# Attention's later steps moved behind the scores in the written order of work, and the probabilities' normalisation moved from VectorE to GpSimd

### Which function is being tuned?

```
scores = einsum('bnqhgd,bnkhd->bnhgqk', qb, kb) * scale + bias      # 128 queries x 256 keys per block
scores = where(valid, scores, -1e30)
m      = max(max(scores), sink)
e      = exp(scores - m)
probs  = (e / (sum(e) + exp(sink - m))).astype(v.dtype)
a      = einsum('bnhgqk,bnkhd->bnqhgd', probs, vb) * silu(g_attn)
```

### What was edited?

T and PV are placed later, at 1.9 and 2.7 slots behind S instead of 0.9 and 1.6, and what follows them (turn, AB) with them. The step norm is split. The reciprocal stays on VectorE, at 0.9; the two products are made by GpSimd, at 1.1, with its own wait for the reciprocal, and T now waits for GpSimd. The factor 0.5 goes from the products to AB. The reciprocal waits for the products of two blocks earlier, since `RD` has two buffers. The chunk GA is given 5.6 j + 4.4 instead of 5.6 j + 3.2 in the order of chunks: GA of head pairs 0, 1 and 6 then stands two slots later than before, those of pairs 2, 3, 4 and 7 one, and that of pair 5 stays; the chunks in between come one earlier.

```
+RECIP, NORM, TRANSPOSE, VALUES = 0.9, 1.1, 1.9, 2.7
+GATE = 4.4
...
-            want.append((5.6 * j + 3.2, "GA", j))
+            want.append((5.6 * j + GATE, "GA", j))
...
-                vector.append((t + 0.55, "norm", p, j, i))
-                tensor.append((t + 0.9, "T", p, j, i))
-                scalar.append((t + 1.02, "turn", p, j, i))
-                tensor.append((t + 1.6, "PV", p, j, i))
+                vector.append((t + RECIP, "recip", p, j, i))
+                pool.append((t + NORM, "norm", p, j, i))
+                tensor.append((t + TRANSPOSE, "T", p, j, i))
+                scalar.append((t + TRANSPOSE + 0.12, "turn", p, j, i))
+                tensor.append((t + VALUES, "PV", p, j, i))
                 if i + 1 == P.group_of(i)[1]:
-                    vector.append((t + 1.72, "AB", p, j, P.groups.index(P.group_of(i))))
+                    vector.append((t + VALUES + 0.12, "AB", p, j, P.groups.index(P.group_of(i))))
...
-                pe.wait_ge(*dve_did["norm", p, j, i])
+                pe.wait_ge(*pool_did["norm", p, j, i])
...
-            elif what == "norm":
+            elif what == "recip":
                 i = step[4]
                 b = (k * P.nb + i) % 2
                 dve.wait_ge(*act_did["exp", p, k, i])
+
+                u = k * P.nb + i - 2
+                if u >= 0:
+                    dve.wait_ge(*pool_did["norm", p, u // P.nb, u % P.nb])
+                elif p:
+                    m = passes[p - 1].nb
+                    dve.wait_ge(*pool_did["norm", p - 1, (8 * m + u) // m, (8 * m + u) % m])
                 dve.reciprocal(out=RD[:, b, :], in_=DEN[:, b, :]).then_inc(*dve_did.of(("recip", p, k, i)))
-                after_own()
-                for h in range(2):
-                    probs = SC[:, b, h, :].bitcast(BF16)[:, 0:256]
-                    dve.tensor_scalar(out=probs, in0=probs, scalar1=RD[:, b, h:h + 1], scalar2=0.5, op0=ALU.mult,
-                                      op1=ALU.mult).then_inc(*dve_did.of(("norm", p, k, i) if h else ("norm0", p, k, i)))
...
-                dve.tensor_tensor(out=AB[:, k, lo:hi], in0=bank(B_PV, hi - lo), in1=SG[:, lo:hi],
-                                  op=ALU.mult).then_inc(*dve_did.of(("AB", p, k, step[4])))
+                dve.scalar_tensor_tensor(out=AB[:, k, lo:hi], in0=bank(B_PV, hi - lo), scalar=0.5, in1=SG[:, lo:hi],
+                                         op0=ALU.mult, op1=ALU.mult).then_inc(*dve_did.of(("AB", p, k, step[4])))
...
+            elif what == "norm":
+                p, k, i = step[2:]
+                b = (k * passes[p].nb + i) % 2
+                pool.wait_ge(*dve_did["recip", p, k, i])
+                for h in range(2):
+                    probs = SC[:, b, h, :].bitcast(BF16)[:, 0:256]
+                    pool.tensor_scalar(out=probs, in0=probs, scalar1=RD[:, b, h:h + 1], scalar2=1.0, op0=ALU.mult,
+                                       op1=ALU.mult).then_inc(
+                                           *pool_did.of(("norm", p, k, i) if h else ("norm0", p, k, i)))
```

### What does the profiler show before the change?

How to read it: one execution, slowest core, us unless ns; L and a number is a source line. 1 busy time by engine, 2 the same in 40 slices (tenths; PEclk the granted TensorE clock), 3 DMA queues, 4 the chain that set the end, 5 groups by cost and what they waited for, 6 DMA issues and landing times.

```text
span 3084.1 us, 55195 instructions; the slowest of 8 cores (3062.8 to 3084.1 us)
## 1 busy us (share of the span) xinstructions
PE 2631.9 (85%) x17908; PEld 1437.2 (47%) x17908; DVE 1845.8 (60%) x3630; ACT 1190.7 (39%) x2533; POOL 447.8 (15%) x891
## 2 busy tenths in 40 slices
PE   5888888887779998989899888999889677899993
PEld 3433444344445555555555444455555444455551
DVE  2555566555555666466665667566655655566657
ACT  1433245414433544135541454245541444144422
POOL 1111111111111111111111111111111111111110
PEclk9999999999999999999999999999999989999996
DMA  8997878797787665655657677766557677977662
GB/s 132 166 163 140 144 128 156 125 155 127 136 136 135 107 103 102 115 100 102 106 96 127 103 117 125 132 112 113 100 96 121 115 125 127 152 121 118 116 112 89
DMA packets 157043, 377.36 MB, mean 122 GB/s; under 512 B 19808, under 2 KB 74592, under 8 KB 156768
## 3 DMA queue, kind: packets, MB, share of 16 engines
q0 software_dynamic: 124368, 334.48, 66.8%
q1 hardware_dynamic: 32400, 39.35, 4.2%
HBM read 699.81 MB, written 8.39 MB: 230 GB/s over the span
## 4 chain that ended last, share of the span: by engine, by line
PE 52%; DVE 22%; issue 12%; ACT 7%; DMA 5%; DVEq 1%; POOL 1%; ACTq 0%; SPq 0%; POOLq 0%
PE psum L485 42%; ACT sc L566 5%; DVE sc L748 4%; DVE nm L754 3%; DMA ws<-wO 3%; PE psum L360 3%; DVE sc L764 2%; DMA bt<-bias 2%; DVE x L842 2%; PE psum L348 2%; PE psum L388 2%; PE psum L455 1%; PE psum L376 1%; DVE uw L675 1%; DVE uw L669 1%
## 5 line engine op out<-in xcount | busy, mean ns | idle before, releaser
L485 PE MATMUL psum<-xb,ws 128*128 128x512 bf16 (+2 forms) x10448 | 1861.0, 324 | 0.0
L485 PEld LDWEIGHTS psum<-xb,ws 128*128 128x128 bf16 x10448 | 888.7, 99 | 687.2 <-issue 51.2
L485 PE MATMUL psum<-ab,ws 128*128 128x512 bf16 (+2 forms) x3328 | 545.8, 326 | 39.1 <-DMA ws<-wO 37.9
L566 ACT ACTIVATE sc<-sc,nm 128x257 bf16<-128x257 f32 x608 | 305.6, 505 | 609.2 <-DVE nm L754 608.2
L485 PEld LDWEIGHTS psum<-ab,ws 128*128 128x128 bf16 x3328 | 284.0, 99 | 297.7 <-issue 62.6
L360 PE MATMUL psum<-idb,sc 128*128 128x128 bf16 x1216 | 120.7, 223 | 286.9 <-DVE sc L764 252.8
L856 POOL DMA_DIRECT2D ws<-wA x305 | 161.5, 529 | 1268.5 <-PE psum L485 941.0
L748 DVE TENSOR_TENSOR sc<-psum,bt 128x512 f32<-128x512 f32 x304 | 208.7, 687 | 132.9 <-PE psum L348 132.3
L573 ACT ACTIVATE pt<-psum 128x512 bf16<-128x512 bf16 x304 | 180.8, 595 | 252.2 <-PE psum L360 251.5
L580 ACT ACTIVATE tt<-x 128x640 f32<-128x640 f32 (+2 forms) x135 | 88.3, 654 | 460.1 <-DVE x L779 460.1
L360 PEld LDWEIGHTS psum<-idb,sc 128*128 128x128 bf16 x1216 | 76.7, 98 | 379.7 <-issue 369.8
(11 more groups left out here) (93 smaller groups left out, 2223.2 us busy)
## 6 DMA issues: line engine op xcount, KB each, us to landing
ws<-wA POOLq DMA_DIRECT2D x306, 512.0 KB, 6.2
ws<-wG POOLq DMA_DIRECT2D x144, 512.0 KB, 6.1
ws<-wO POOLq DMA_DIRECT2D x144, 512.0 KB, 6.9
bt<-bias SPq DMA_DIRECT2D x72, 256.0 KB, 5.6
we<-wE POOLq DMA_DIRECT2D x144, 64.0 KB, 5.8
x<-xT SPq DMA_DIRECT2D x32, 256.0 KB, 9.0
outT<-x SPq DMA_DIRECT2D x16, 320.0 KB, 2.2
wp<-wP POOLq DMA_DIRECT2D x36, 128.0 KB, 6.2
```

What stands on the lines that cost most here:

```text
L485: mm = pe.matmul(PS(base + lo, base + hi), lhsT=W[:, dc, :], rhs=src[:, lo:hi], start=(m == 0), stop=(m == DC - 1))
L566: act.activation(out=s.bitcast(BF16)[:, 0:257], in_=s[:, 0:257], func=AF.Exp, bias=NM[:, b, h:h + 1], accum_out=DEN[:, b, h:h + 1]).then_i ...
```

### How long did it take before?

| engine | busy, us | share of the span | instructions |
|---|---|---|---|
| TensorE, matmuls (PE) | 2631.9 | 85% | 17908 |
| TensorE, weight loads (PEld) | 1437.2 | 47% | 17908 |
| VectorE (DVE) | 1845.8 | 60% | 3630 |
| ScalarE (ACT) | 1190.7 | 39% | 2533 |
| GpSimd (POOL) | 447.8 | 15% | 891 |

### What did the forecast say?

TensorE bounds the kernel, its largest wait being T for VectorE's normalisation. 259 + 25 + 7 - 24 - 10 - 25 = 232 us off 3085.6 gives 2853.6; with the median 4.7 above, 2858 us, range 2800 to 2985.

### Did it help?

The edit saved 7.8% of the run time.

The change makes the kernel 7.7% faster: the ratio to before is 0.9225, with a 95% interval of 0.9202 to 0.9247. Executions in which some of the cores show a much lower mean granted clock than the others are left out here and in what follows, among them two of the four of the changed kernel (2946.29 and 3027.81 us); the other two took 2848.8 and 2849.46 us, and the profiled one is the first of these. The forecast was 2858 us.

What follows compares the result with a forecast made beforehand.

Steps and rivals of the forecast that it cites:

- Idle before T: TensorE's idle time before the transposes of the probabilities: 259 of 286.9 us goes.
- thirteen long ones: Stalls at T longer than the room gained, the longest 9.21 us; their excess, 28 us in sum, stays.
- d: Time of one normalisation product on GpSimd: taken as 0.55 us, between 0.42 and 1.10.
- The hold by VectorE: A GpSimd read blocked by a VectorE instruction with two SBUF inputs: up to 0.68 us, a fifth of it counted.
- Tails and clock: On TensorE: 25 us of matmul tails saved at some 150 vanished stalls, 7 us from a less lowered clock.
- Queues: Normalisations between weight loads in GpSimd's queue, and other VectorE and ScalarE steps serving a denser TensorE: 25 us charged.
- Weights: DMA pace takes back 24 us (pass 0: 11, pass 2: 10, pass 7: 3); output weights at pass ends 10 more.
- Chain and slack: From S to T 5.04 us, fitting rooms of passes of 3, 4, 5 blocks with 1.7, 3.5, 5.3 to spare.
- Rival of the slow GpSimd: T waits for GpSimd's products: 3150 us at d = 3.0, slower than before from about d = 2.6; chance 0.10.
- Their going is no gain by itself: VectorE's 147 us of normalisations lie beside TensorE's work, so removing them gains nothing by itself.

Runs made afterwards that it cites:

- half-weights run: The change with only half of every weight tile loaded, the other half filled once with a constant: 2815.32 us, 0.9103 of before.
- twice and four-times runs: The change with each GpSimd product made once more, or three times more, into an unread tile: 2900.1 to 2915.96 us (0.9406) and 3426.46 us (1.1086).
- the place alone: The change with both products kept on VectorE: 2852.48 us (0.9229) with PV at 3.0 and GA at 4.7, 2859.49 us (0.9252) with PV at 2.7.
- the kernel with GpSimd alone: The change with T, PV and GA at their old places, reciprocal at 0.55, products on GpSimd at 0.7: 3385.45 us, 1.0947 of before.

### Why was the prediction right, and where it was not?

The direction, the mechanism and the total hold: 232 was worked out, 236.9 was measured in the span. That the total came out this well is luck: the idle time that went and the waits that came back each turned out 11 us worse than reckoned (247.7 for 259; 70.4 for the 24, 10 and 25 that were charged), and tails and clock gave 28 more than was credited.

- *Idle before T:* 259 was predicted to go, 247.7 went. This is right, though by a wrong chain: the stalls that stay are not the excess of thirteen long ones alone, but short waits in 9 and 11 of the 24 blocks of the two passes of 3 blocks as well.
- *d:* 0.55 was taken, 0.597 measured, 0.470 in the median. This is right:

```profile
L909 POOL TENSOR_SCALAR sc<-sc,rd x608: 467/470/1619, 60.4 to 2715.1; 128x256 bf16<-128x256 bf16 x152
```

(Line 909 by itself: duration min, median, max.) The hold by VectorE adds 0.13 in the mean and 1.15 at worst, so 1.10 for d was no upper end for a single product. It shows in the timeline: 390 of the 608 products met no VectorE instruction with two inputs in SBUF, and none of these took more than 0.511; the 218 that met one took 0.821 in the mean. The rule of the Trainium skill cited for it (SBUF — State Buffer, "Who interferes with whom") has these two kinds of instruction contend, and the trace agrees; a hold in front of every normalisation was not seen.
- *Tails and clock:* 25 and 7 were credited, 59.6 was measured as TensorE's busy time. This term was mis-sized, the clock in it above all: TensorE was busy for 157 us at the lower clock before and is for 73 now, and half of the 85 less, 42, is the clock's part by the same estimate as above; the other 17 are about what 103 waits fewer (266 to 163 on TensorE in all) give at the 0.17 of the prediction. The runs show that idle time and busy time go together three times: busy time 104 up with 195 of idle at T, 190 up with 445, 60 down with 248. The mean granted clock went from 0.961 to 0.977.
- *Queues:* 25 was charged, and some 70 us of waits came back in all. This term failed, in size and in place. The prediction looked at GpSimd's queue, where the wait was feared and is not: the room of PV behind T had grown with the move by 0.1 slots, and was taken as enough by leaving it out. With T no longer the last to come, ScalarE's copy is (33.8), and PV's 0.3 slots more bring some 20 us.
- *Weights:* 24 was charged for the DMAs' pace and 10 at the output projections. The wait there went from 37.9 to 35.0, so the 10 did not come. Of the 24 the half-weights run leaves 11 at most, and of the 11 in pass 0 only 3; the step that took two engines near their bounds to slow each other was too dear.
- *Chain and slack:* 5.04 us with 1.7, 3.5 and 5.3 to spare. This step failed. It took one undisturbed block and the reciprocal's old place; the reciprocal was moved too, and the chain is some 7.2. In the passes of 3 blocks nothing is to spare, which the twice and four-times runs show.
- *Rival of the slow GpSimd:* the mechanism is right, its price and its point are not: the kernel turns slower near d = 1.5, not 2.6, and at 2.24 it is already 11% slower. With d at 0.6 it did not decide.
- *"Their going is no gain by itself"* of VectorE's 147 us: not so once PV has room. With PV at 3.0 the place alone gives 0.9229, with GpSimd 0.9163; with PV at 2.7, 0.9252 against 0.9225, the difference is not clear of the intervals. The Trainium skill (GPSIMD Engine Reference, "Engine selection") sends elementwise work to VectorE; by the single product that is right here (0.285 in the earlier trace rows against 0.597), by the kernel's time with PV at 3.0 it is not, since VectorE's place in the order was worth more than the product's duration.

### What carries over to other kernels?

Where engines run strictly in a written order, the question is not how long a chain of steps takes but how much room its consumer has behind its producer; look for the wait that occurs in nearly every block and move the consumer. Reckon the chain from all blocks, with every step at its new place, and check the room of each later consumer as well, for it is the next to wait. Count idle time of TensorE at more than its face: here it cost a quarter to a half as much again in busy time.

### What was not expected of the hardware?

That idle time in front of a few small matmuls is worth so much more than itself: in the kernel with GpSimd alone, 195 us of idle and 104 us of longer matmuls. And how flat the chip is to who does the products: VectorE does one in 0.285 us and GpSimd in 0.597, and with PV at 3.0 the slower engine gives the faster kernel, by 20 us.
